# Stick-breaking attention with keys in pairs in the last query tile, and FFN's relu and square on ScalarE

**Trace summary.** How to read it: one execution, slowest core, us unless ns; L and a number is a source line. 1 busy time by engine, 2 the same in 40 slices (tenths; PEclk the granted TensorE clock), 3 DMA queues, 4 the chain that set the end, 5 groups by cost and what they waited for, 6 DMA issues and landing times.

```text
span 984.4 us, 18477 instructions; the slowest of 8 cores (982.0 to 984.4 us)
## 1 busy us (share of the span) xinstructions
PE 928.3 (94%) x5056; PEld 408.2 (41%) x5056; DVE 688.4 (70%) x1049; ACT 557.2 (57%) x765; POOL 28.6 (3%) x56
## 2 busy tenths in 40 slices
PE   1479999999999999999999999999999999999998
PEld 1234444434444434343434344444444444444443
DVE  1058959767857898987777788986645566665557
ACT  4068899998898998888888851362121111111110
POOL 4000000000000000000000000000000000000000
PEclk9889999999999999999999999999999999999999
DMA  9998202200632163155555558259155052300013
GB/s 177 165 208 188 87 2 44 45 1 3 150 84 46 60 161 68 35 87 86 87 86 86 88 132 253 76 98 140 33 86 87 1 86 36 51 1 2 33 72 153
DMA packets 28318, 83.22 MB, mean 85 GB/s; under 512 B 14400, under 2 KB 14528, under 8 KB 22592
## 3 DMA queue, kind: packets, MB, share of 16 engines
q0 software_dynamic: 7488, 50.33, 30.6%
q1 hardware_dynamic: 20736, 31.71, 10.5%
HBM read 118.73 MB, written 8.39 MB: 129 GB/s over the span
## 4 chain that ended last, share of the span: by engine, by line
PE 89%; DMA 5%; issue 2%; DVE 2%; ACT 1%; POOL 0%; DVEq 0%; ACTq 0%; SPq 0%; another core or an unknown queue 0%; POOLq 0%
PE ps L1122 23%; PE ps L1110 23%; PE ps L1045 8%; PE ps L1089 6%; PE ps L1139 6%; PE ps L1015 5%; PE ps L1133 5%; PE ps L1170 4%; DMA arena<-w_in 4%; PE ps L1153 4%; PE ps L1032 3%; PE ps L1174 1%; PE ps L996 1%; DMA arena<-x 1%; PE ps L1022 1%
## 5 line engine op out<-in xcount | busy, mean ns | idle before, releaser
L1122 PE MATMUL ps<-arena 128*128 128x512 bf16 x1024 | 228.7, 379 | 1.2 <-DVE arena L1479 1.2
L1110 PE MATMUL ps<-arena 128*128 128x512 bf16 x1024 | 228.9, 379 | 0.3 <-issue 0.3
L1506 DVE TENSOR_TENSOR arena<-arena 128x1024 bf16<-128x1024 f32 (+3 forms) x160 | 169.5, 1060 | 46.4 <-ACT arena L1299 45.6
L1272 ACT ACTIVATE arena<-ps 128x512 f32<-128x512 f32 x96 | 56.9, 596 | 234.8 <-PE ps L1110 174.6
L1284 ACT ACTIVATE arena<-ps 128x1024 f32<-128x1024 f32 (+3 forms) x160 | 143.3, 896 | 32.4 <-PE ps L1174 20.9
L1292 ACT ACTIVATE arena<-arena 128x1024 bf16<-128x1024 f32 (+3 forms) x160 | 148.9, 931 | 9.6
L1479 DVE TENSOR_TENSOR arena<-arena 128x512 bf16<-128x512 f32 x128 | 88.3, 692 | 93.9 <-ACT arena L1272 90.2
L1299 ACT ACTIVATE arena<-ps 128x1024 f32<-128x1024 f32 (+3 forms) x160 | 142.3, 890 | 16.6 <-PE ps L1139 15.7
L1122 PEld LDWEIGHTS ps<-arena 128*128 128x128 bf16 x1024 | 98.3, 98 | 122.2 <-issue 6.4
L1110 PEld LDWEIGHTS ps<-arena 128*128 128x128 bf16 x1024 | 98.5, 98 | 117.1 <-issue 3.1
L1486 DVE TENSOR_TENSOR arena<-ps,arena 128x512 f32<-128x512 f32 x128 | 88.4, 691 | 37.6 <-PE ps L1122 35.1
(11 more groups left out here) (93 smaller groups left out, 623.3 us busy)
## 6 DMA issues: line engine op xcount, KB each, us to landing
arena<-w_ff POOLq DMA_DIRECT2D x28, 1024.0 KB, 15.8
arena<-w_ada POOLq DMA_DIRECT2D x12, 1024.0 KB, 11.0
arena<-x SPq DMA_DIRECT2D x16, 512.0 KB, 7.0
out<-arena SPq DMA_DIRECT2D x15, 512.0 KB, 2.6
arena<-x SPq DMA_DIRECT2D x3, 2048.0 KB, 20.2
arena<-w_in POOLq DMA_DIRECT2D x4, 1024.0 KB, 59.8
arena<-w_out SPq DMA_DIRECT2D x8, 512.0 KB, 4.5
arena<-w_in POOLq DMA_DIRECT2D x4, 512.0 KB, 31.5
```

The lines of the kernel that those rows point to most:

```text
L1110: last = pe.matmul(bank(BANK[g]), lhsT=ring[base + h][:, kc % 4, ffc * 128:(ffc + 1) * 128], rhs=h2T[t][:, kc, :], start=kc == 0, stop=kc ...
L1122: last = pe.matmul(bank(BANK[g]), lhsT=gT[s % 2][:, ffc, tbi * 128:(tbi + 1) * 128], rhs=ring[base + 2 + h][:, ffc % 4, fh * 512:(fh + 1) ...
L1506: dve.tensor_tensor(out=a_v[n % NA][:, :, qlo:512], in0=u_v[n % 4][:, :, qlo:512], in1=r_v[n % 2][:, :, qlo:512], op=ALU.mult).then_inc(v_ ...
```

**Old kernel.**

| | us |
|---|---|
| time, median of 3 runs (986.8 to 1009.07) | 987.99 |
| profiled execution: its time | 985.92 |
| profiled execution: span of the slowest core | 984.4 |
| PE busy (5056 matmuls) | 928.3 |
| DVE busy | 688.4 |
| ACT busy | 557.2 |

**Computes.**

```python
z = q @ k.T * scale                                # per head, causal
log_beta = log_sigmoid(z)
log_1mb = where(causal, log_beta - z, 0)           # = -log(1 + exp(z))
rc = cumsum(log_1mb, reverse=True)                 # over the keys
log_rem = concat([rc[..., 1:], 0])
a = where(causal, exp(log_beta + log_rem), 0)      # = exp(z) * exp(rc)
o = a @ v
...
f = square(relu(h2 @ w_ff1)) @ w_ff2               # 1024 -> 4096 -> 1024
x = x + gate2 * f
```

**Change tried.** In query tile 3, head pairs 1 to 3, key tiles 0 to 2 (36 of the 160 units), two blocks of 128 keys become one unit of 256: block b takes keys 2p + b, read from k with a step of two columns, so that two neighbouring keys lie on one partition. With u0 and u1 of the two blocks, VectorE makes (1 + u0) * u1 (VX, in place of u1) and adds u0 (VZ), since (1 + u0)(1 + u1) = 1 + u0 + (1 + u0) u1; one logarithm, one triangle and complement, and one exp follow for both, and then a product and a value matmul for each block. v is copied for it with its keys in the same order, SBUF to SBUF, by 24 transfers of 64 partitions. VA of the first block multiplies u0, that of the second (1 + u0) u1. In the rows of tile 3 from head pair 1 on, six buffers hold u instead of four, and a value matmul comes six blocks behind its scores instead of four. FFN steps 0 to 3 have relu and square on ScalarE instead of VectorE, and half of the second norm's scaling of tile 0 (N) goes to ScalarE. The planner's durations are adjusted and its order is made anew.

```diff
+PAIRED = {(3, c, t) for c in (1, 2, 3) for t in range(3)}
 for _i in range(NTT):
     for _c in range(4):
-        for _kb in range(4 * _i + 3, -1, -1):
-            UNITS.append((_i, _c, _kb))
+        for _t in range(_i, -1, -1):
+            for _k in (1, 0) if (_i, _c, _t) in PAIRED else (3, 2, 1, 0):
+                _g = 2 if (_i, _c, _t) in PAIRED else 1
+                BLOCKS += [(len(UNITS), _b) for _b in range(_g)]
+                UNITS.append((_i, _c, _g, (4 if _g == 1 else 2) * _t + _k))
...
+NUB = 4
+NUB2 = 6
...
+LAG = 4
+LAG2 = 6
+WIDE = (3, 1)
...
     if k == "N":
-        return task[1] > 0 and task[2] % 2 == 0
+        return task[2] % 2 == 0
...
+F1A = (0, 1, 2, 3, 4, 5, 6, 7)
+def eng(x):
...
+    if k == "F1":
+        return "A" if x[1] < 4 and x[2] in F1A else "D"
...
+    vs_v = [v_v[:, 4:8, :], v_v[:, 8:12, :], view(32, [128, 4, 512], BF16)]
-    u_v = [view(72 + 4 * i, [128, 2, 512], F32) for i in range(4)]
+    u_v = [view(o, [128, 2, 512], F32) for o in (72, 76, 80, 84, 40, 56)]
...
+        def pair_values(t):
+            for s in range(2):
+                for hp in range(2):
+                    for b in range(2):
+                        sp.dma_start(out=vs_v[t][64 * hp:64 * hp + 64, 2 * s + b, :], in_=v_v[b:128:2, 4 * t + 2 * s + hp, :]).then_inc(ld_vs[t], 16)
+        sp.wait_ge(p_z, Z2)
...
+        pair_values(2)
+        sp.wait_ge(p_o, Z30)
...
+        pair_values(1)
...
+        pair_values(0)
...
     # scores
-    last = pe.matmul(ZP[:, h, qlo:512], lhsT=k_v[64 * h:64 * h + 64, c, kb * 128:(kb + 1) * 128], ...)
+    keys = slice(kb * 128, (kb + 1) * 128) if g == 1 else slice(kb * 256 + b, (kb + 1) * 256, 2)
+    last = pe.matmul(ZP[:, h, qlo:512], lhsT=k_v[64 * h:64 * h + 64, c, keys], ...)
...
     # ScalarE
+            if k == "F1" and eng(task) == "A":
...
+                act.activation(out=bank(BANK[task]), in_=bank(BANK[task]), func=AF.Relu).then_inc(a_ev, 1)
+                act.wait_ge(a_ev, e - 1)
+                act.activation(out=gT[s % 2][:, ffc, :], in_=bank(BANK[task]), func=AF.Square).then_inc(a_ev, 1)
...
     # VectorE
+            if x[0] == "VX":
...
+                dve.scalar_tensor_tensor(out=u_v[U_AT[m + 1]], in0=u_v[U_AT[m]], scalar=1.0, in1=u_v[U_AT[m + 1]], op0=ALU.add, op1=ALU.mult).then_inc(v_x, 1)
+            elif x[0] == "VZ":
...
+                dve.tensor_tensor(out=r_v[R_AT[n]], in0=u_v[U_AT[m]], in1=u_v[U_AT[m + 1]], op=ALU.add).then_inc(v_z, 1)
```

More of the change, by code:

```diff
@@ new lines, with first_of, last_of_row @@
+NU = len(UNITS)
+NB = len(BLOCKS)
+def first_of(n):
+    i, c, g, k = UNITS[n]
+    return g == 1 and k == 4 * i + 3
+def last_of_row(n):
+    return n == NU - 1 or first_of(n + 1)
+B0 = [BLOCKS.index((n, 0)) for n in range(NU)]
+Z2 = B0[next(n for n, u in enumerate(UNITS) if u[:2] == (3, 0))]
+Z30 = B0[next(n for n, u in enumerate(UNITS) if u[:2] == (3, 1))]
+COMPS = [sum(1 for m in range(n) if not last_of_row(m)) for n in range(NU + 1)]
+PAIRS = [sum(1 for u in UNITS[:n] if u[2] == 2) for n in range(NU + 1)]
@@ new lines, with diag, tile_of, slots @@
+LASTU = [n for n in range(NU) if last_of_row(n)]
+def qlo_of(n):
+    i, c, g, k = UNITS[n]
+    return max(0, k - 4 * i) * 128 if g == 1 else 0
+def diag(n):
+    i, c, g, k = UNITS[n]
+    return g == 1 and k >= 4 * i
+def tile_of(n):
+    i, c, g, k = UNITS[n]
+    return k // 4 if g == 1 else k // 2
+def slots(items, allowed):
+    slot, prev, last = {}, {}, {}
+    for n, x in enumerate(items):
+        s = min(allowed(x), key=lambda k: last.get(k, (-1, None))[0])
+        slot[x] = s
+        prev[x] = last[s][1] if s in last else None
+        last[s] = (n, x)
+    return slot, prev
@@ L49 @@
+NUB = 4
+NUB2 = 6
+NR = 2
+NR2 = 2
+NS = 3
+NA = 3
+NA2 = 3
+LAG = 4
+LAG2 = 6
+WIDE = (3, 1)
+u_slots = lambda m: range(NUB2 if UNITS[BLOCKS[m][0]][:2] >= WIDE else NUB)
+r_slots = lambda n: range(NR2 if UNITS[n][:2] >= WIDE else NR)
+a_slots = lambda m: range(NA2 if UNITS[BLOCKS[m][0]][:2] >= WIDE else NA)
+U_AT, U_PREV = slots(range(NB), u_slots)
+R_AT, R_PREV = slots(range(NU), r_slots)
+A_SLOT, A_PREV = slots(range(NB), a_slots)
 FSTEPS = [(0, 0), (1, 0), (2, 0), (3, 0)] + [(q, t) for q in (3, 0, 1, 2) for t in (1, 2, 3)]
@@ L67, in on_act @@
     return False
+ON_ACT = ()
+F1A = (0, 1, 2, 3, 4, 5, 6, 7)
+def eng(x):
+    k = x[0]
+    if k == "C":
+        return "A" if x[3] == 0 and "C" in ON_ACT else "D"
+    if k == "X":
+        return "A" if x[1] == 0 or "X" in ON_ACT else "D"
+    if k == "NS":
+        return "A" if x[1] or "NS" in ON_ACT else "D"
+    if k == "F1":
+        return "A" if x[1] < 4 and x[2] in F1A else "D"
+    return "A" if k in ON_ACT else "D"
 def apart(task):
@@ L124, in modes @@
         return "ff"
-    n = t[1]
-    first = "v" if avs_of(n) else "s"
-    if n >= NU:
+    m = t[1]
+    first = "v" if avs_of(m) else "s"
+    if m >= NB:
         return first + "v"
-    return first + ("f" if UNITS[n][2] >= 4 * UNITS[n][0] and not MASK else "s")
+    return first + ("f" if diag(BLOCKS[m][0]) else "s")
 def took(e, t):
@@ L138, in took @@
             n = t[1]
-            return 2 * w(n) + (2 * w(n - 1) if n and UNITS[n - 1][2] > 0 else 0)
+            return 2 * w(n) + (2 * w(n - 1) if n and not last_of_row(n - 1) else 0)
         if k == "PB":
-            n = t[1]
-            s = sum(w(u) for u in avs_of(n))
-            if n < NU:
+            m = t[1]
+            s = sum(w(BLOCKS[x][0]) for x in avs_of(m))
+            if m < NB:
+                n = BLOCKS[m][0]
                 s += w(n) + (SWITCH["v", "s"] if s else 0)
-                if UNITS[n][2] >= 4 * UNITS[n][0] and not MASK:
+                if diag(n):
                     s += 0.11 + SWITCH["s", "f"]
@@ L186, with pb_of, avs_of @@
 ALIAS = False
[L189 to L201, removed]
+def pb_of(m):
+    return m // 2 * 2 + (LAG2 if UNITS[BLOCKS[m // 2 * 2][0]][:2] >= WIDE else LAG)
+AVS = {}
+for _m in range(NB):
+    AVS.setdefault(pb_of(_m), []).append(_m)
+def avs_of(m):
+    return AVS.get(m, [])
+PB_END = pb_of(NB - 1) + 1
 def held_for(t):
@@ L332, in plan @@
             if h == 0:
-                op("P", x, ("M", ("w2", s if s < 4 else -1, FSTEPS[s][0])), *[("D", ("F1", s, f)) for f in range(8)])
+                op("P", x, ("M", ("w2", s if s < 4 else -1, FSTEPS[s][0])), *[(eng(("F1", s, f)), ("F1", s, f)) for f in range(8)])
             else:
@@ L355, in plan @@
         op("D", ("W", kc), ("M", ("wo", kc)), ("D", ("A", 4)), ("D", ("A", 5)), *tile_ops(3, ("Q",)))
-    for n, (i, c, kb) in enumerate(UNITS):
-        op("P", ("PA", n), ("A", ("AL", n)), ("A", ("AR", n - 1)) if n else None, ("P", ("PA", n - 1)) if n else None)
[L358 to L368, removed]
+    for m, (n, b) in enumerate(BLOCKS):
+        i, c = UNITS[n][:2]
+        op("P", ("PB", m), ("A", ("AU", m - 1)) if m else None, ("D", ("QB", i, c)), ("D", ("QB", i, 4 + c)), ("P", ("PB", m - 1)) if m else None)
+        op("A", ("AU", m), ("P", ("PB", m)), ("D", ("VA", U_PREV[m])) if U_PREV[m] is not None else ("P", ("O", 0, 3, 1, 1)) if U_AT[m] >= NUB else None)
+        op("D", ("VA", m), ("A", ("AR", n)), ("P", ("PB", pb_of(A_PREV[m]))) if A_PREV[m] is not None else ("M", ("vs", 0)) if A_SLOT[m] >= NA else None)
@@ new lines, in plan @@
+    for n, (i, c, g, kb) in enumerate(UNITS):
+        m = B0[n]
+        r = R_PREV[n]
+        old = ("D", ("VA", B0[r] + UNITS[r][2] - 1)) if r is not None else None
+        if g == 2:
+            op("D", ("VX", n), ("A", ("AU", m)), ("A", ("AU", m + 1)))
+            op("D", ("VZ", n), ("D", ("VX", n)), old)
+        op("P", ("PA", n), ("A", ("AL", n)), ("A", ("AR", n - 1)) if n else None, ("P", ("PA", n - 1)) if n else None)
+        op("A", ("AL", n), ("D", ("VZ", n)) if g == 2 else ("A", ("AU", m)), ("P", ("PA", n - NS + 1)) if n >= NS else None)
+        op("A", ("AR", n), ("P", ("PA", n)), old)
+        if last_of_row(n):
+            r = 4 * i + c
+            op(eng(("VS",)), ("VS", r), ("P", ("PB", pb_of(m + g - 1))) if eng(("VS",)) == "A" else ("D", ("VY", r)), ("P", ("SA",) + divmod(r - 1, 4)) if r else None)
+            op(eng(("VY",)), ("VY", r), ("P", ("PB", pb_of(m + g - 1))), *([("D", ("XN", 3, b)) for b in range(4)] if i >= 2 else []),
@@ L369, in plan @@
                *([("D", ("XN", 1, b)) for b in range(4)]), ("D", ("W", 7)) if i == 3 else None)
-            op("P", ("SA", i, c), ("D", ("VS", m)))
+            op("P", ("SA", i, c), (eng(("VS",)), ("VS", r)))
             op("D", ("SA", i, c), ("P", ("SA", i, c)))
[L372 to L380, removed]
+    for m in range(NB, PB_END):
+        op("P", ("PB", m), ("P", ("PB", m - 1)))
@@ L382, in plan @@
+    for m, (n, b) in enumerate(BLOCKS):
+        i, c, g, kb = UNITS[n]
+        pb = ops[("P", ("PB", pb_of(m)))]
+        pb.append(("D", ("VA", m)))
+        if first_of(n) and n:
+            pb.append((eng(("VY",)), ("VY", 4 * i + c - 1)))
+            if eng(("VS",)) == "A":
```

(57 more changed lines are left out.)

166 lines of the change are left out of this document (98 added, 68 removed).

**Outcome.** Run time stayed within half a per cent, down by 0.39%.

The changed kernel took 983.02 us (median of 10 runs) beside 986.86 us for the kernel before; the ratio is 0.9961, with a 95% interval of 0.9950 to 0.9972. That is 0.4% faster, 3.8 us, where 15.6 us were forecast. In some runs part of the cores show a lower granted clock and take longer (up to 1137 us); such runs are left out of every ratio here.

What follows compares the result with a forecast made beforehand. TensorE was taken to bound the kernel where the change acts: 72 matmuls at 0.217 us save 15.6 us, 1 us taken back and 1 us given for waits cancel, so 988.0 - 15.6 = 972.4 us, with 966 to 982 for 8 in 10.

Steps and rivals of the forecast that it cites:

- no total grows elsewhere: ScalarE loses 37 us and takes 38 us; VectorE gains 43 us and gives back 44 us.
- off the path: ScalarE's and VectorE's exchanged work, 37 to 44 us each way, was taken to add nothing to the time.
- FFN matmuls would fill what attention leaves: On TensorE during attention, FFN matmuls were to take the slots attention left free; no separate size given.
- 1 us for new waits: Allowance of 1 us for three PSUM banks now emptied by a ScalarE that also serves attention.
- 1 us back: TensorE's 2.5 us idle in 380 to 420 us may shrink as half the second norm's scaling goes to ScalarE.
- attention need not take longer: In one paired row of heads VectorE needs 29 us plus FFN; before, ScalarE alone needed 45 us.
- The route to a slower kernel: Longer pair chain and queued relus stall TensorE over 2 us in each of 18 pairs: 38 us, 1010 us; slower 0.05.

**Why the prediction was wrong.**

The prediction was 972.4 us, a gain of 15.6 us; the changed kernel took 983.0 us, a gain of 3.8 us. The direction was right, the size was four times too large.

**Right: what is removed, and its price in slots.** It said that 72 matmuls of 512 columns leave TensorE, at 0.217 us each. The count fell from 5056 to 4984, and the slot still measures 0.217 us. It also said that no total grows elsewhere: ScalarE went from 557.2 to 554.8 us busy and VectorE from 688.4 to 683.2 us.

**Wrong: "off the path".** The prediction took ScalarE's and VectorE's new work off the path because their totals do not grow, said that FFN matmuls would fill what attention leaves, and allowed 1 us for new waits. That 1 us is the term that failed, and the main cause of the outcome is ScalarE: relu and square of FFN's first layer, 32 times 2 x 0.6 us, now queue between attention's exps and logarithms of 1.0 us, and TensorE, in a fixed order, waits for both kinds, 4.6 us in all from 420 to 660 us where it had waited 0.4 us for ScalarE. With the relu alone left out (19 us of ScalarE work) and every order kept, the kernel was 5.3 us faster (ratio to the kernel before 0.9907 where the change has 0.9961), and TensorE's waits of 2.5 us ahead of FFN's second layer vanished. That run does not tell how much of it is the queue and how much the relu's own 0.6 us between FFN's two layers. The rival, that a pair's longer chain through VectorE makes the waits, moves little: with its product and its sum done on half of the columns the kernel was about 1 us faster in two runs, and the waits for ScalarE stayed but for one of 0.5 us. The prediction also took 1 us back for TensorE's idle time between 380 and 420 us, as half of the second norm's scaling of the first tile leaves VectorE. VectorE's busy time there fell from 38.1 to 36.1 us, but TensorE idled 3.2 us instead of 2.5, and on the slowest cores FFN's first matmul began at 420.1 us instead of 420.2 us, so that 1 us did not show.

**Wrong: where the FFN matmuls that fill would come from.** FFN steps 0 to 3 ran ahead and attention fell behind: the last exp of attention began at 588.9 us, 9 us later than before, though the prediction said that attention need not take longer. It had compared, for one row of attention (a pair of heads over all keys), VectorE's busy time after the change (29 us and FFN) with ScalarE's before it (45 us), and these are no bound for the order that was planned. It also left out what ScalarE keeps: a row loses six logarithms and six exps, 6 x (1.06 + 1.01) = 12.4 us, and by an estimate takes some 11 us of relu and square in their place (38 us over the 160 us of steps 0 to 3). Part of the lateness is ScalarE's load and not the order: counted from FFN's first matmul, attention's last exp began after 159.7 us in the kernel before, 168.8 us in the changed one and 163.9 us with the relu left out and the order kept. Whether attention's late end costs time by itself was not tested.

**Missed: the stage behind attention.** The prediction carried the whole saving to the end of the kernel. The last matmul of the output projections behind attention began 8.0 us earlier (640.4 us against 648.4 us), but FFN's step 4 began only 5.4 us earlier, since the planner ranks the second norm's scaling on VectorE as if it were ready 16 us later than it is; TensorE idled 2.5 us for the norm and then, on four of the eight cores and the slowest among them, ran at a mean clock of 0.67 to 0.80 from 644 to 648 us, 1.6 us more. With that hold taken away for one tile the kernel was 2.7 us faster (978.1 us, ratio 0.9934), and counted from FFN's first matmul seven of its cores took 2.4 to 4.2 us less than the changed kernel's.

**The account.** Of 15.6 us forecast 11.8 us are missing (15.6 less 3.8). By the slowest cores' traces 7.6 us of them were lost by the last matmul of the output projections, 2.6 us between it and FFN's step 4, and 1.6 us behind that, by the clock. ScalarE's relu accounts for 5.3 us of the first part, as measured with it left out, and the norm's place for the other two, 4.2 us, of which 2.7 us came back in the time when it alone was mended; both were not mended together. Some 2.3 us of the first part stay open; TensorE's waits of 0.7 us each for VectorE at the first output projection after attention and at the last sum of squares are among them, and were not tried. A run from the other side agrees on the size: with 66 of the saved matmuls issued again the kernel was 8.8 us slower and not 14.3 us, so 5.5 us of slots had become gaps.

**The two halves.** The prediction treated the move to ScalarE as neutral company for the pairs. Pairs alone took 998.6 us and the move alone 993.4 us, beside 984.9 us before: both lose. Pairs fill VectorE (38.5 of 40 us) and leave ScalarE at 19.7; the move fills ScalarE (37.5) and leaves VectorE at 20.0. On top of the move pairs are worth 12.3 us, where their slots are 15.6 us. Both of these kernels have orders of their own, so their losses hold for the orders that this planner makes.

**The route to a slower kernel** that was named, over 2 us of stall in each of 18 pairs by a longer chain and by relus queued on ScalarE, did not occur at that size. Its second half, relus queued behind attention's operations, did, at about a seventh of the 38 us named.

**What to carry to other kernels.**

Where an engine with a fixed order feeds on two others that are 80 to 90% busy, equal totals do not mean no cost: ask what each of its matmuls waits for, and price a new operation in a shared queue by the waits it adds, not by the queue's idle time. Follow a saving stage by stage to the end; it may be given back where a planner's fixed delay or priority was tuned to the old timing. When a change has two halves that trade load between two engines, time each alone before crediting one of them.

**What the runs showed of the hardware.**

In the changed kernel TensorE waits 2.5 us ahead of FFN's step 4 on every core. On cores 0, 1, 6 and 7 a lower granted clock followed, 0.67 to 0.80 on average from 644 to 648 us, where part of the stretch is at 1.2 GHz instead of 2.4: on core 7, 24 matmuls took 6.99 us instead of 5.4. On cores 2 to 5 the same wait was followed by none:

```profile
core 3: us, PE busy (x) PEld busy (x) DVE busy (x) ACT busy (x) POOL busy (x), PEclk, DMA share, GB/s
644.00:648.00 4.00, 4.00 (x20) 1.85 (x19) 2.76 (x5) 2.13 (x6) 0.00 (x0) 1.00 0.93 117
```

With FFN's relu left out a wait of 2.5 us at the same place was followed by a lower clock on all eight cores (0.88 from 630 to 644 us). Nor does it take a long wait. With the norm not held back, core 5 showed three waits of 0.52, 0.35 and 0.69 us within 3 us, and then eight matmuls in 3.50 us instead of 1.90, while the other seven cores ran through the same place at 1.00. So a short wait can cost 1.6 us beyond its own length on one core and nothing on the next, and the slowest core sets the time.

Relu and square cost ScalarE the same (599 and 597 ns for 512 columns), and an exp of 1,024 takes 1,024 ns, so (1024 - 597) / 512 = 0.83 ns a column. The Trainium skill, in "ScalarE: Activation LUTs", section "Step-by-step: what each stage is for", has the same 0.833 ns for every function; the traces agree.
